# Squares of the input summed by ScalarE from a second load of the tokens in rows, with GpSimd's other early work on ScalarE and VectorE

**Trace summary.** The page is one execution under the profiler, slowest core; times in us unless marked ns, Lnnn a source line. Parts: engine busy times, 40 slices in busy tenths (PEclk is TensorE's granted clock), DMA queues, the critical chain, the costliest instruction groups (busy, mean ns, idle before and its releaser), DMA issues.

```text
span 709.3 us, 9131 instructions; the slowest of 8 cores (696.7 to 709.3 us)
## 1 busy us (share of the span) xinstructions
PE 636.0 (90%) x3480; PEld 484.6 (68%) x3480; DVE 386.2 (54%) x606; ACT 301.8 (43%) x562; POOL 249.4 (35%) x214
## 2 busy tenths in 40 slices
PE   0748799999998978798998998998999999999997
PEld 0746688899997966576877877788997333345532
DVE  5696333498878872549458375544662032563012
ACT  5284411467555642445355354445663021433010
POOL 5073683164655367326054072103543010100000
PEclk9987989999999999999999999999999999999999
DMA  6784312467564613010120110668779987999995
GB/s 183 229 261 150 111 60 66 142 194 216 192 197 153 208 59 102 18 60 1 59 61 1 60 60 1 245 218 305 214 229 298 344 312 262 305 340 325 328 332 214
DMA packets 35212, 126.19 MB, mean 178 GB/s; under 512 B 3936, under 2 KB 4192, under 8 KB 35168
## 3 DMA queue, kind: packets, MB, share of 16 engines
q1 hardware_dynamic: 35168, 125.60, 54.8%
HBM read 125.06 MB, written 0.52 MB: 177 GB/s over the span
## 4 chain that ended last, share of the span: by engine, by line
PE 62%; DVE 18%; issue 7%; ACT 6%; POOL 4%; DMA 3%; SPq 0%; DVEq 0%; POOLq 0%; ACTq 0%
PE bank L1608 12%; PE bank L1943 11%; PE bank L1630 6%; PE bank L1631 6%; PE bank L1632 6%; PE bank L1612 5%; DVE low_a L1076 5%; PE bank L1928 4%; PE bank L1932 2%; POOL acc_k L547 2%; DVE mx L1313 2%; PE bank L1989 2%; DVE xq L1077 2%; POOL acc_k L545 1%; ACT high_a L709 1%
## 5 line engine op out<-in xcount | busy, mean ns | idle before, releaser
L1076 DVE TENSOR_TENSOR low_a<-raw_a,high_a 128x1024 fp32r<-128x1024 f32 x94 | 140.2, 1504 | 56.4 <-ACT high_a L709 56.0
L709 ACT ACTIVATE high_a<-raw_a 128x1024 fp32r<-128x1024 f32 x110 | 113.7, 1053 | 51.6 <-DMA raw_a<-in_wo 24.4
L1608 PE MATMUL bank<-xq,high_a 128*128 128x384 f32 x320 | 97.6, 371 | 24.2 <-DVE low_a L1076 23.1
L1608 PEld LDWEIGHTS bank<-xq,high_a 128*128 128x128 f32 x320 | 61.4, 193 | 25.5 <-DVE low_a L1076 20.8
L1612 PE MATMUL bank<-xq,low_a 128*128 128x192 f32 x320 | 78.5, 255 | 0.0
L1608 PE MATMUL bank<-qn,high_a 128*128 128x384 f32 x256 | 75.9, 366 | 2.1 <-POOL low_a L615 2.1
L1612 PE MATMUL bank<-qn,low_a 128*128 128x192 f32 x256 | 62.8, 255 | 1.0 <-DVE qn L1076 1.0
L1612 PEld LDWEIGHTS bank<-xq,low_a 128*128 128x128 f32 x320 | 62.3, 196 | 0.0
L1630 PE MATMUL bank<-high_a,c_hi 128*128 128x512 f32 x128 | 52.2, 408 | 3.5 <-DVE kr_l L1076 2.2
L1632 PE MATMUL bank<-high_a,c_lo 128*128 128x512 f32 x128 | 51.1, 400 | 0.0
L1631 PE MATMUL bank<-low_a,c_hi 128*128 128x512 f32 x128 | 51.0, 399 | 0.0
(11 more groups left out here) (280 smaller groups left out, 1308.3 us busy)
## 6 DMA issues: line engine op xcount, KB each, us to landing
raw_c<-in_bin SPq DMA_DIRECT2D x34, 512.0 KB, 8.6
raw_a<-in_gate SPq DMA_DIRECT2D x32, 512.0 KB, 4.2
raw_a<-in_wo SPq DMA_DIRECT2D x32, 512.0 KB, 4.9
raw_b<-in_bin SPq DMA_DIRECT2D x30, 512.0 KB, 9.8
raw_c<-in_wob SPq DMA_DIRECT2D x20, 512.0 KB, 13.8
raw_a<-in_qup SPq DMA_DIRECT2D x12, 512.0 KB, 4.4
raw_b<-in_wob SPq DMA_DIRECT2D x12, 512.0 KB, 18.0
raw_a<-in_ckv SPq DMA_DIRECT2D x10, 512.0 KB, 6.0
```

The source lines that it names most:

```text
L709: return nc.scalar.activation(dst, src, ACT.Copy)
L1076: return nc.vector.tensor_tensor(dst, src, high.bitcast(F32), ALU.subtract)
L1608: return nc.tensor.matmul(dst[:, 0:2 * WIN], w_hi[:, cols], acts[:, k, :], start=first, stop=last)
```

**Starting point.**

| what | value |
|---|---|
| time, median of 3 runs | 710.75 us (707.89 to 711.64) |
| profiled execution | 711.11 us |
| its span, slowest of 8 cores | 709.3 us (cores 696.7 to 709.3) |
| busy: TensorE, VectorE, ScalarE, GpSimd | 90%, 54%, 43%, 35% of the span |
| ScalarE's copy of one 128x1024 unit to its high part, mean | 1053 ns |
| VectorE's subtraction of one 128x1024 unit, mean of 94 | 1504 ns |
| chain that ended last, share | TensorE 62%, VectorE 18%, issue 7%, ScalarE 6%, GpSimd 4%, DMA 3% |

**Reference program.**

```python
def rms_norm(x, g):
    return x * rsqrt(mean(x * x, axis=-1) + EPS) * g

def mla_mixer(h, ...):                       # h = rms_norm(x, a_norm)
    c_q, c_kv, k_rope, gate = split(h @ w_in)
    q = rms_norm(c_q, g_qa) @ w_q_up         # 16 heads of 128 + 64
    kv = rms_norm(c_kv, g_kva) @ w_kv_up
    ...                                      # norms of heads, rotary, causal attention
    return (o * silu(gate)) @ w_o
```

**Modification.** The tokens are loaded a second time with tokens on partitions: `xw` (4 units of 96 by 1024, the core's window) and `xs` (8 units of 128 by 1024, all tokens). ScalarE squares each unit in place and sums along its row in the same instruction, so that GpSimd's squares and sums, ScalarE's squares of `xk` and two sums on TensorE are gone. The new loads pass through the same six slots, two ahead of each of six units of `ckv`. GpSimd's other early work moves: squares of the query latents, of the queries and of the rotary key go to ScalarE; the low parts that it made in the gate stage, the low parts of the key latents and the gate's scaling and SiLU product go to VectorE. The order of VectorE's work among the key latents changes with it.

```diff
         add("xk", XK_UNITS // 2)
         add("ckv", 1)
         add("xk", XK_UNITS // 2)
-        add("ckv", 2 * KL + 1)
+        add("ckv", 1)
+        for i in range(2):
+            add("xw", 2)
+            add("ckv", 1)
+        for i in range(TT):
+            add("xs", 2)
+            add("ckv", 1)
+        add("ckv", 2)
...
-        self.pool_low = [self.start["gate"][4] <= r < self.start["kup"][0] and r % 4 == 3
-                         or r >= self.start["wo"][0] + 2 * POOL_EVERY and r % POOL_EVERY == 0
-                         for r, (name, _) in enumerate(self.src)]
-        self.low = [sum(self.pool_low[r] == self.pool_low[q] for q in range(r + 1)) for r in range(len(self.src))]
+        self.pool_low = [r >= self.start["wo"][0] + 2 * POOL_EVERY and r % POOL_EVERY == 0
+                         for r in range(len(self.src))]
+        self.low = [sum(self.pool_low[r] == self.pool_low[q] and self.src[q][0] not in ("xw", "xs")
+                        for q in range(r + 1)) for r in range(len(self.src))]
...
                 before = plan.before[r]
                 if before is not None:
                     kind, n = plan.src[before]
-                    if kind not in ("xq", "xk"):
+                    if kind not in INPUTS:
                         sp.wait_ge(s_used, used(before))
+                    elif kind in ("xw", "xs"):
+                        sp.wait_ge(s_hi, before + 1)
                     else:
                         sp.wait_ge(*low_part(before))
-                        sp.wait_ge(s_sqk if kind == "xk" else s_sqx, n + 1)
                 n = XQ_CH * WIN if name == "xq" else UW
-                sp.dma_start(raw(r, n), io[name][i]).then_inc(ld[plan.slot[r]], 16)
+                sp.dma_start(raw(r, n)[0:HT if name == "xw" else P, :], io[name][i]).then_inc(ld[plan.slot[r]], 16)
...
-            for i in range(XQ_UNITS):
...
-            def input_squares(i):
-
-                pool.wait_ge(s_sqk, i + 1)
...
-            for i in range(XK_UNITS // 2):
-                input_squares(i)
-            for j in range(KL):
-                pool.wait_ge(s_pd, N_CQ + j + 1)
-                nc.gpsimd.tensor_tensor(cq_sq[:, j, :], cq_raw[:, j, :], cq_raw[:, j, :],
-                                        ALU.mult).then_inc(s_cqsq, 1)
-            input_squares(XK_UNITS // 2)
-            factors(0, HT, 2)
-            for i in range(XK_UNITS // 2 + 1, XK_UNITS):
-                input_squares(i)
             pool.wait_ge(s_pos, 16)
             pool.wait_ge(s_cst, 16)
             link(nc.gpsimd.tensor_copy(pos_f[:, :], pos_i[:, :]))
             link(nc.gpsimd.tensor_scalar(angle[:, :], pos_f[:, :], cst[:, C_INV:C_INV + 1], 1.0, ALU.mult, ALU.mult))
+            whole_turns(0.0)
+            factors(0, HT, 2)
             factors(1, HT, 2)
-            whole_turns(0.0)
-            factors(2, P, TT)
             within_pi(0.0, sines)
             whole_turns(0.25)
+            factors(2, P, TT)
             within_pi(0.25, cosines)
-
-            def gate_scale(b):
-
-                pool.wait_ge(s_pd, gates_at[8 * b + 7] + 1)
-                pool.wait_ge(s_rq, 1)
...
             factors(3, P, TT)
...
-            def latents_low(k):
...
-            def query_squares(i):
-                pool.wait_ge(s_pd, queries_at[i] + 1)
...
-                if name in ("xq", "xk"):
+                if name in ("xw", "xs"):
+                    rows, sums = (HT, ss_w) if name == "xw" else (P, ss_k)
+                    v = raw(r, UW)[0:rows, :]
+                    nc.scalar.activation(v, v, ACT.Square,
+                                         accum_out=sums[0:rows, i // 2, i % 2:i % 2 + 1]).then_inc(s_hi, 1)
+                elif name in ("xq", "xk"):
                     ch, dst, w = (XQ_CH, xq, WIN) if name == "xq" else (XK_CH, xk_hi, S)
                     for c in range(ch):
                         k = ch * i + c
                         ins = copy(dst[:, k, 0:w], raw(r, UW)[:, c * w:(c + 1) * w], gains[:, G_A + k:G_A + k + 1])
                     ins.then_inc(s_hi, 1)
-                    if name == "xk":
-                        if i >= XK_RING - 1:
-                            act.wait_ge(s_acc, XQ_UNITS + i - XK_RING)
-                        square(squares_xk(i), raw(r, ch * w)).then_inc(s_sqk, 1)
...
+            def latent_query_squares(j):
+                act.wait_ge(s_pd, N_CQ + j + 1)
+                square(cq_sq[:, j, :], cq_raw[:, j, :]).then_inc(s_cqsq, 1)
+
             for j in range(KL):
                 splits(end_cq(j))
                 second_half(N_CQ + j)
+                if j:
+                    latent_query_squares(j - 1)
 
             for j in range(KL):
                 splits(end_ckv(j))
+                if j == 0:
+                    latent_query_squares(KL - 1)
...
-                    act.wait_ge(s_acc, XQ_UNITS - 1 + XK_RING + 1)
                 if j >= 2:
-                    act.wait_ge(s_sum, 2 + j)
+                    act.wait_ge(s_sum, j)
...
+                if i >= Q_RING:
+                    act.wait_ge(s_qs, i + 1 - Q_RING)
+                square(q_sq[:, i % Q_RING, :], q_raw[:, i % Q_RING, :]).then_inc(s_qsq, 1)
...
+                    square(kr_sq[0:ROPE, :], kr0[0:ROPE, :]).then_inc(s_krsq, 1)
...
             def input_mean():
-                dve.wait_ge(s_sum, 1)
-                link(nc.vector.tensor_scalar(mean_q[0:HT, :], bank[2][0:HT, 0:2], 1.0 / D, EPS, ALU.mult, ALU.add))
+                dve.wait_ge(s_hi, unit("xw", 3) + 1)
+                link(nc.vector.tensor_tensor(mean_q[0:HT, :], ss_w[0:HT, :, 0], ss_w[0:HT, :, 1], ALU.add))
+                link(nc.vector.tensor_scalar(mean_q[0:HT, :], mean_q[0:HT, :], 1.0 / D, EPS, ALU.mult, ALU.add))
...
             def key_mean():
-                dve.wait_ge(s_sum, 3)
-                link(nc.vector.tensor_scalar(mean_k[:, :], bank[4][:, 0:TT], 1.0 / D, EPS, ALU.mult, ALU.add))
+                dve.wait_ge(s_hi, unit("xs", 2 * TT - 1) + 1)
+                link(nc.vector.tensor_tensor(mean_k[:, :], ss_k[:, :, 0], ss_k[:, :, 1], ALU.add))
+                link(nc.vector.tensor_scalar(mean_k[:, :], mean_k[:, :], 1.0 / D, EPS, ALU.mult, ALU.add))
...
             def latents_out(j):
                 dve.wait_ge(s_sqc, j + 1)
-                dve.wait_ge(s_acc, XQ_UNITS - 1 + (XK_RING + 2 if j < 2 else XK_RING + 3))
                 nc.vector.tensor_copy(ckv[:, j, :], bank[(N_CKV + j) % 2][:, :]).then_inc(s_pd, 1)
 
             splits(end_ckv(0))
+            latents_out(0)
+            splits(end_ckv(1))
             input_mean()
-            latents_out(0)
             query_mean()
             spread(0, HT, 2)
-            splits(end_ckv(1))
             latents_out(1)
-            key_mean()
+            splits(end_ckv(2))
             dve.wait_ge(s_spread, 1)
             nc.vector.tensor_copy(r_q[:, :], bank[2][:, 0:WIN]).then_inc(s_rq, 1)
             spread(1, HT, 2)
-            splits(end_ckv(2))
             latents_out(2)
+            splits(end_ckv(3))
+            key_mean()
             queries_scaled()
             spread(2, P, TT)
-            splits(end_ckv(3))
             latents_out(3)
...
+            def gate_scaled(b):
+
+                dve.wait_ge(s_pd, gates_at[8 * b + 7] + 1)
+                v = gate[:, 8 * b:8 * b + 8, :]
+                nc.vector.tensor_tensor(v, v, r_q[:, :].unsqueeze(1).to_broadcast([P, 8, WIN]),
+                                        ALU.mult).then_inc(s_gm, 1)
+
+            def gate_silu(b):
+
+                dve.wait_ge(s_th, b + 1)
+                v = gate[:, 8 * b:8 * b + 8, :]
+                nc.vector.scalar_tensor_tensor(out=v, in0=th[:, :, :], scalar=1.0, in1=v, op0=ALU.add,
+                                               op1=ALU.mult).then_inc(s_gate, 1)
+
+            def latents_low(k):
+                dve.wait_ge(s_ch, k + 1)
+                rest(c_lo[:, k, :], ckv[:, k, :], c_hi[:, k, :]).then_inc(s_cl, 1)
...
+                if j in (2, 3):
+                    latents_low(2 * j - 4)
+                    latents_low(2 * j - 3)
+                if j == 8:
+                    gate_scaled(0)
+                if j == 10:
+                    gate_silu(0)
...
+            gate_scaled(1)
             rotate(PAIRS_A - 1)
             queries_low(Q_CHUNKS - 2)
             queries_low(Q_CHUNKS - 1)
             head_pair_low(PAIRS_A - 1)
+            gate_silu(1)
...
-            pe.wait_ge(s_acc, XQ_UNITS - 1)
-            token_sums(bank[2], [acc_q[:, c * WIN:(c + 1) * WIN] for c in range(XQ_CH)], HT)
...
-                    pe.wait_ge(s_acc, XQ_UNITS - 1 + XK_UNITS)
-                    token_sums(bank[4], [acc_k[:, :]], P)
...
+    shared["xs"] = np.ascontiguousarray(arr(x)[0].reshape(TT, P, 2, UW).transpose(0, 2, 1, 3).reshape(2 * TT, P, UW))
```

More of the change, by code:

```diff
@@ L84 @@
 XQ_UNITS, XQ_CH = 4, 4
-XK_UNITS, XK_CH, XK_RING = 8, 2, 4
+XK_UNITS, XK_CH = 8, 2
+INPUTS = ("xq", "xk", "xw", "xs")
 def pair_of(i):
@@ L142, in __init__ @@
         count = 0
```

(43 more changed lines are left out.)

**Outcome.** About level: a run takes 0.46% less time than it did.

The changed kernel takes 706.15 us in the median of 16 runs, the kernel before 709.97 us in 16 runs beside it. The ratio is 0.9954, 95% interval 0.9934 to 0.9974: faster by 0.46%, 3 to 4 us. I had forecast 8 us. The profiled execution took 705.93 us with a span of 704.1 us (core 5); the spans of the eight cores have a mean of 699.35 us, 701.30 us before.

What follows compares the result with a forecast made beforehand. Until the latents are projected, TensorE was taken to wait for inputs from ScalarE and VectorE. 13 us gained before the key latents, 9 lost among them and 4 gained in the gate stage made 8 us: 702.5 us, range 691 to 714.

Steps and rivals of the forecast that it cites:

- TensorE begins about 8 us sooner: At the start: eight VectorE subtractions no longer run beside GpSimd's squares, so TensorE begins about 8 us sooner.
- The key latents begin 13 us sooner: Before the key latents: their projection, which began at 53.38 us, begins near 40 us, 13 us gained.
- 5 to 6: Before the key latents: without GpSimd's sums and ScalarE's squares, an estimated 5 to 6 us more gained.
- 9 us are lost among the key latents: Among the key latents: weights requested only half a chunk ahead, factors behind late splits and lower clock cost 9 us.
- 1 to 2 us for late weights on each of five units: Among the key latents: weights requested half a chunk ahead arrive late, losing 1 to 2 us on each of five units.
- 3 us for factors that follow late splits: Among the key latents: factors that now follow late splits lose some 3 us.
- some clock: Among the key latents: some granted clock is lost, within the minus 9 us, with no size of its own.
- The gate stage gains 4 us: Gate stage: VectorE's added work offsets its lost stretching; TensorE's idling shrinks from about 5 us to 1, plus 4.
- Nothing later moves: After the gate stage: no change in time.
- The forecast's way to a slower kernel: Each ckv unit waits 3 to 4 us, much of the stage at low clock: about 716 us; slower had chance 0.17.

**Why the prediction had the direction right and the size wrong.**

The main cause, in numbers (means of eight cores): with GpSimd's work gone beside VectorE the key latents began 11.2 us sooner and the gate stage took 5.1 us less; but among the key latents TensorE lost 14.4 us, since VectorE now prepares the norms' factors only behind the split of a late weight (the subtraction that gives the weight's low part). With VectorE's factor work put ahead of those splits, and nothing else altered, that stretch took 70.40 us instead of 83.64 (69.26 before the change), and the kernel had a ratio of 0.9751 to the kernel before instead of 0.9954: with the weights as late as they are, this order costs 13 us of the stretch and about 14 us of the time.

Point by point, for a forecast of 13 us gained ahead of the key latents, 9 us lost among them, 4 gained in the gate stage, and 702.5 us in all (706.15 us was measured, a gain of 3.8 us instead of 8):

1. *TensorE begins about 8 us sooner, since eight subtractions of VectorE no longer run beside GpSimd.* Right: 19.41 to 11.83 us, and the eight took 2.72 us instead of 11.20. With GpSimd's squares and sums put back, their result unused, the eight took 11.15 us, TensorE began at 19.29 us, and the kernel's ratio rose to 1.0034. The Trainium skill, "SBUF — State Buffer", section "SBUF: two separate sides", says that a VectorE instruction with two inputs in SBUF and a GpSimd instruction that reads SBUF exclude each other for a whole instruction. The trace agrees: these subtractions read two tensors, and in the kernel before one of the eight takes 1682 ns in the median, 1966 at the longest and 406 at the shortest; the difference of the last two is about the length of one GpSimd instruction beside them (1.47 to 1.81 us).

2. *The key latents begin 13 us sooner.* Nearly: 11.2 us in the mean (52.13 to 40.88). The gain after the first matmul was 3.7 us, not 5 to 6. The stretching that it rests on is in the traces (four subtractions of `xk` took 6.45 us beside GpSimd's sums, and six took 4.07 us in the changed kernel), but what GpSimd's sums and ScalarE's squares each cost was not tried. In the changed kernel ScalarE waits 4.10 us (to 24.28 us) and 2.59 us (to 17.84 us) for weights of the query latents, so part of the sooner start is spent waiting for loads. That part is small: with GpSimd's squares of the query input put back, and TensorE beginning at 19.29 us, this stretch took 28.28 us instead of 29.05.

3. *9 us are lost among the key latents: 1 to 2 us for late weights on each of five units, 3 us for factors that follow late splits, some clock.* This is the step that failed, in size and in kind. The loss was 14.4 us. On the slowest core TensorE waited 0.5 us for a split weight within the stretch, and 9.0 us (3.67, 1.55, 3.78 us) for diagonals, the small matrices that VectorE makes from the norms' factors. In the mean of the eight cores it waited 8.5 us for diagonals, 1.7 us for split weights (2.2 before the change) and 1.6 us for a square of the query latents. The late weight hardly stops TensorE itself; it stops VectorE, which runs its instructions in the order of the program, and with it the short work behind the split: a mean whose inputs were there at 64.46 us started at 76.40. I had seen that order and gave it 3 us. The square is the same thing on ScalarE: the change moved it there from GpSimd, behind the copy of a late weight, and the forecast gave it nothing. With the second load in two buffers of its own, so that weights are requested earlier, the same stretch fell from 83.3 to 73.9 us on the four cores that were read: late loads are needed for most of the loss as well. The second load's bytes and squares by themselves are not: without the second load at all the stretch took 69.08 us, only 1.3 us less than with it and the better order.

4. *The clock.* I gave it "some". On the slowest core (core 5) the stretch took 83.11 us, and 69.45 with VectorE's factor work ahead of the splits. Of the 13.7 us between them, 9.0 are the waits for diagonals. An estimate of the rest is the time that the granted clock was short of full, by stretches: 17.6 us at 0.84, 14 at 0.88, 17 at 0.90 and 16.6 at 0.79 make 9.7 us; with the other order 17.1 at 0.84 and 14 at 0.88 make 4.4. The difference, 5.3 us, and the waits make 14.3, close to the 13.7 measured. The clock has two levels, 1.2 and 2.4 GHz, and such a share is read as a mix of both. It was 0.79 of full in the 16.6 us that follow 18 us with TensorE busy for 13.0; with the other order it was full in the last 12.5 us, after 26 us with TensorE busy for 25.4.

5. *The gate stage gains 4 us.* Right: 5.1 us. VectorE has more to do there, but its work is no longer stretched: one subtraction of a weight took 1.75 to 1.79 us in the mean of a core between 128 and 248 us before the change, and 1.22 us after it. Late in the stage TensorE is busy for 39.69 of 40 us, 36.97 before, and GpSimd is idle. That it is GpSimd's absence, and not ScalarE's part, was read from the traces and not tried by itself.

6. *Nothing later moves.* Right: the rest to the end took 449.94 us before and 449.99 after.

The forecast's way to a slower kernel, each weight making TensorE wait 3 to 4 us, did not come: all waits for split weights together are 1.7 us in the mean.

**What to carry to other kernels.**

When short work that another engine waits for gets a new place in an engine's order, ask what it will stand behind: a few instructions of 0.15 to 1.4 us became three waits of TensorE, 9.0 us with an estimated 5 us of clock behind them, since they stood behind a subtraction whose input had yet to land. Put such work ahead of the instruction that waits for a load, as soon as its own inputs are there. And when a load is set between others in a ring of slots, count how far ahead the others can still be requested; here it fell from six weight units to two.

**What the runs showed of the hardware that I had not expected.**

The clock's share: the diagonals' matmuls and the chunk behind them took 16.0 us after TensorE's wait of 3.78 us (110.35 to 126.35 us, most of the 16.6 us granted 0.79 of full speed), and 12.7 us at full clock where VectorE's order left no such wait. The level can be read from single matmuls of one kind:

```profile
94.03 0.69 PE L1603 MATMUL bank<-diag,cst 96*128 96x96 f32 x4 [1.55 <-DVE diag L1015]
...
95.71 0.40 PE L1588 MATMUL bank<-xk_lo,high_a 128*128 128x512 f32 x1
...
114.36 0.63 PE L1588 MATMUL bank<-xk_lo,high_a 128*128 128x512 f32 x1
```

On this core (the slowest) such matmuls took 0.63 us for a time after the waits of 2.56, 3.67 and 3.78 us, and 0.40 us after the wait of 1.55 us. On the other five cores that waited for ScalarE's square, for 1.7 to 2.5 us, slow matmuls followed too.

The second load of 5.8 MB itself cost nearly nothing: with it and the better order of VectorE the stretch took 70.40 us, without it 69.08, and in the changed kernel the key latents' weights landed in 5.1 us in the median, 6.0 before.
